# A decoder layer on one core: values product in quarters, state product as three fp32r matmuls, and another order on VectorE

### What is the reference?

```python
proj = xn @ w_in                                   # q, k, v, z, xbc, dt, gates
p = jnp.where(valid, jnp.exp(scores - m[..., None]), 0.0)      # band: own and previous block
denom = p.sum(axis=-1) + jnp.exp(sink - m)
probs = p / denom[..., None]
attn = jnp.einsum('bnhgqs,bnshd->bnqhgd', probs, vb) @ w_attn_o
xbc = silu(causal_dwconv(xbc, ssd_conv_w, ssd_conv_b))         # 4 taps
states = jnp.einsum('bclgn,bclgjp->bcgjpn', bc, xc * decay_states[..., None])
# h_new = h * chunk_decay + states;  y = (diagonal part + off-diagonal part + skip) * silu(z)
mix = (gate_a * attn + gate_s * (groupnorm(y) @ w_ssd_o)) @ w_out
h = x + mix;  h = h + gated_conv_mlp(rmsnorm(h));  out = rmsnorm(h)
```

### Which lines change?

- Values: each matmul becomes one of 64 keys by 64 queries of 4 heads (256 columns), and two quarters of the band that the mask leaves empty are not multiplied. The two key halves go into two banks (2 and 7): ScalarE copies bank 2 out, VectorE adds bank 7, and the split into high and low parts reads the sum.
- The scaling of the probabilities by 1/denominator goes from one VectorE instruction to four on ScalarE.
- The state product becomes three fp32r matmuls; ScalarE rounds both operands to their high parts and VectorE makes their remainders. The last chunk of a group no longer makes the scaled x that nothing reads.
- In convolution chunks VectorE's order is now taps, first half of the next weight remainder, ridden stages, second half, SiLU; it was whole remainder, ridden stages, taps, ridden stages, SiLU. The slots of attention move by up to a unit and the first decay load is one ScalarE slot later.

```diff
-    ("PE", "scores", 1), ("PE", "probs_t", 5), ("PE", "values", 7), ("ACT", "own_scores", 1),
-    ("ACT", "exponentials", 4), ("ACT", "attended_hi", 10),
-    ("DVE", "mask_and_max", 1), ("DVE", "probabilities", 4), ("DVE", "probs_t_masked", 7),
-    ("DVE", "attended_lo", 10))
+    ("PE", "scores", 1), ("PE", "probs_t", 6), ("PE", "values", 8), ("ACT", "own_scores", 1),
+    ("ACT", "exponentials", 4), ("ACT", "probabilities", 5), ("ACT", "attended_left", 11), ("ACT", "attended_hi", 12),
+    ("DVE", "mask_and_max", 1), ("DVE", "denominators", 4), ("DVE", "probs_t_masked", 8),
+    ("DVE", "attended_sum", 11), ("DVE", "attended_lo", 12))
...
-ATT_AT = (-4.5, -3.25, -2, -0.5, 1, 2.75, 4.5, 6.25, 8, 9.75, 11.5, 13, 14.25, 15.5, 16.75, 18)
+ATT_AT = (-4.5, -3.25, -2, -0.75, 0.75, 2.5, 4.25, 6, 7.75, 9.25, 11, 12.5, 13.75, 15, 16.25, 17.5)
...
+        if _n == 0 and _w == "load_decay":
+            _v = -6
...
+                    elif what == "attended_left":
+                        if n % 2:
+                            eng.wait_ge(a_pv, n // 2 + 1)
+                            A.activation(att[:, :, :, :].rearrange("p h j q -> p (h j q)"), PS[:, 2, :],
+                                         ACT.Copy).then_inc(a_left, 1)
+                    elif what == "probabilities":
+                        eng.wait_ge(a_rd, n + 1)
+                        for j in range(GQ):
+                            ins = A.activation(Pr[:, n % 2, j, :], Pr[:, n % 2, j, :], ACT.Identity,
+                                               scale=rden[:, n % 2, j:j + 1])
+                        ins.then_inc(a_pr, 1)
...
+                        if n % NT < NT - 1:
+                            A.activation(b_hi[:, :], PS[:, 3, 0:P], ACT.Copy)
                         A.activation(bncb[:, :], PS[:, 3, 0:2 * P], ACT.Copy).then_inc(d_bcs, 1)
+                    elif what == "decayed_hi":
+                        if n % NT < NT - 1:
+                            eng.wait_ge(d_xcd, (NT - 1) * (n // NT) + n % NT + 1)
+                            A.activation(xcd_hi[:, :], xcd_of[n // 8][:, :], ACT.Copy).then_inc(d_xh, 1)
...
-                        V.tensor_tensor(Pr[:, k, :, :], Pr[:, k, :, :], bcast(rden[:, k, :], GQ, P),
-                                        ALU.mult).then_inc(a_pr, 1)
...
+                    elif what == "attended_sum":
+                        if n % 2:
+                            eng.wait_ge(a_left, n // 2 + 1)
+                            av = att[:, :, :, :].rearrange("p h j q -> p (h j q)")
+                            V.tensor_tensor(av, av, PS[:, 7, :], ALU.add).then_inc(a_sum, 1)
...
+                    elif what == "decayed_lo":
+                        if cc < NT - 1:
+                            eng.wait_ge(d_bcs, n + 1)
+                            V.tensor_tensor(b_lo[:, :], bncb[:, 0:P], f32(b_hi[:, :]), ALU.subtract).then_inc(d_bl, 1)
+                            eng.wait_ge(d_xh, (NT - 1) * g + cc + 1)
+                            V.tensor_tensor(xcd_lo_of[n // 8][:, :], xcd[:, :], f32(xcd_hi[:, :]),
+                                            ALU.subtract).then_inc(d_xl, 1)
...
-                elif 1 < c + 1 < len(CHUNKS) and c not in (AT[("out", 3)], AT[("up", 0)]):
+                elif 1 < c + 1 < len(CHUNKS) and c not in (AT[("out", 3)], AT[("up", 0)]) and kind not in ("bc", "xs"):
                     split(c + 1)
...
                 for u in range(2):
-                    rides(c, u, 0)
                     if kind not in ("bc", "xs"):
+                        rides(c, u, 0)
                         rides(c, u, 1)
...
+                        if u == 0:
+                            split(c + 1, part=(0,))
+                        rides(c, u, 0)
                         rides(c, u, 1)
+                        if u == 0:
+                            split(c + 1, part=(1,))
...
-                        take(7, a_ol, n // 2 + 1)
-                        for back in (1, 0) if b_ else (0,):
+                        take(2, a_left, n // 2 + 1)
+                        take(7, a_sum, n // 2 + 1)
+
+                        def part(keys, queries, back, start, stop):
+
                             for hh in range(2):
...
+                                ks, qs = slice(keys * HD, keys * HD + HD), slice(queries * HD, queries * HD + HD)
+                                probs = ptp_of[hh][ks, :, qs] if back else ptc[ks, hh, :, qs]
+                                ins = T.matmul(PS[hh * HD:(hh + 1) * HD, (2, 7)[keys],
+                                                  queries * GQ * HD:(queries + 1) * GQ * HD]
+                                               .rearrange("p (j q) -> p j q", j=GQ),
+                                               v[ks, b_ - back, (g + hh) * HD:(g + hh + 1) * HD],
+                                               probs, start=start, stop=stop)
+                            return ins
+
+                        if b_:
+                            part(0, 0, 1, True, False)
+                            part(1, 1, 1, True, False)
+                            part(0, 0, 0, False, True)
+                            part(1, 1, 0, False, True)
+                            part(0, 1, 0, True, True)
+                            ins = part(1, 0, 1, True, True)
+                        else:
+                            part(0, 0, 0, True, True)
+                            part(1, 1, 0, True, True)
+                            part(0, 1, 0, True, True)
+                            ins = part(1, 0, 0, True, True)
...
-                            T.matmul(PS[:, 6, :], bncb[:, 0:P], xcd[:, :], start=True, stop=True)
+                            three(PS[:, 6, :], (b_hi[:, :], b_lo[:, :]),
+                                  (xcd_hi[:, :], xcd_lo_of[n // 8][:, :]), True, True)
```

More of the change, by code:

```diff
@@ L113 @@
     ("ACT", "load_start_decay", 4), ("ACT", "bc_out", 1), ("ACT", "start_decay", 5),
-    ("ACT", "squares", 7), ("ACT", "clamp_0", -3), ("ACT", "clamp_1", -2), ("ACT", "decay", -1), ("DVE", "x_dt", 2),
-    ("DVE", "decayed_cb", 3), ("DVE", "new_state", 5), ("DVE", "gated_y", 5), ("POOL", "mask_cb", 0),
+    ("ACT", "squares", 7), ("ACT", "decayed_hi", 2), ("ACT", "clamp_0", -3), ("ACT", "clamp_1", -2), ("ACT", "decay", -1), ("DVE", "x_dt", 2),
+    ("DVE", "decayed_lo", 3), ("DVE", "decayed_cb", 3), ("DVE", "new_state", 5), ("DVE", "gated_y", 5), ("POOL", "mask_cb", 0),
     ("POOL", "x_skip_term", 1), ("POOL", "sum_tiles", 1))
@@ L215, in hybrid_layer @@
         Pr = sb("probs", [P, 2, GQ, P], 132)
+        att = sb("attended", [P, 2, GQ, HD], 136)
         ptc = sb("probs_t_cur", [P, 2, GQ, P], 138)
@@ L225, in hybrid_layer @@
         bncb = sb("b_nat_cb", [P, 2 * P], 182)
+        b_hi = sb("b_nat_hi", [P, P], 183.5, F32R)
+        b_lo = sb("b_nat_lo", [P, P], 182, F32R)
+        xcd_hi = sb("xdt_decayed_hi", [P, SEQ], 193.5, F32R)
+        xcd_lo_of = [sb(f"xdt_decayed_lo{i}", [P, SEQ], o, F32R) for i, o in enumerate((142, 174))]
         sq2 = sb("y_sq_sums", [P, NT, P], 203.5)
@@ L252, in hybrid_layer @@
         dt = sb("dt", [P, NT, NH], 199)
-        nacs = sb("neg_acs", [P, NT, NH], 199.5)
-        cdec = sb("chunk_decay", [P, NT, NH], 193.5)
+        cdec = sb("chunk_decay", [P, NT, NH], 199.5)
         dsk = sb("d_cols", [P, 16], 200.25)
@@ L337, in hybrid_layer @@
         a_df = sem("att_sinkdiff")
+        a_left, a_sum = sem("att_left"), sem("att_summed")
         a_tp, a_ptm, a_pv, a_oh, a_ol = [sem("att_" + s) for s in (
@@ L345, in hybrid_layer @@
              "x_skip", "st_scaled", "diag", "yoff", "yadd", "yskip", "y", "sq", "sq1", "sq2", "sum", "state")]
+        d_xh, d_bl, d_xl = sem("ssd_xcd_hi"), sem("ssd_b_lo"), sem("ssd_xcd_lo")
         g_bc = sem("gnorm_broadcast")
@@ L621, in rides @@
                         g, b = att_step(n)
-                        eng.wait_ge(a_pv, n // 2 + 1)
-                        A.activation(a_hi[:, (g // 2) * GQ:(g // 2) * GQ + GQ, b * P:(b + 1) * P],
-                                     PS[:, 7, :].rearrange("p (j q) -> p j q", j=GQ),
+                        eng.wait_ge(a_sum, n // 2 + 1)
+                        A.activation(a_hi[:, (g // 2) * GQ:(g // 2) * GQ + GQ, b * P:(b + 1) * P]
+                                     .rearrange("p j (h q) -> p h j q", h=2), att[:, :, :, :],
                                      ACT.Copy).then_inc(a_oh, 1)
@@ L664, in rides @@
                             eng.wait_ge(d_mm, n)
+                            eng.wait_ge(d_bl, (NT - 1) * (n // NT) + min(n % NT, NT - 1))
+                        if n % NT < NT - 1:
+                            A.activation(b_hi[:, :], PS[:, 3, 0:P], ACT.Copy)
                         A.activation(bncb[:, :], PS[:, 3, 0:2 * P], ACT.Copy).then_inc(d_bcs, 1)
+                    elif what == "decayed_hi":
+                        if n % NT < NT - 1:
+                            eng.wait_ge(d_xcd, (NT - 1) * (n // NT) + n % NT + 1)
```

(41 more changed lines are left out.)

### What does the profiler show before the change?

How to read it: one execution, slowest core, us unless ns; L and a number is a source line. 1 busy time by engine, 2 the same in 40 slices (tenths; PEclk the granted TensorE clock), 3 DMA queues, 4 the chain that set the end, 5 groups by cost and what they waited for, 6 DMA issues and landing times.

```text
span 1028.8 us, 13393 instructions
## 1 busy us (share of the span) xinstructions
PE 1019.6 (99%) x5095; PEld 832.2 (81%) x5095; DVE 642.0 (62%) x909; ACT 457.5 (44%) x818; POOL 69.4 (7%) x112
## 2 busy tenths in 40 slices
PE   9999999999999999999999999999999999999997
PEld 8887777777788888888888888898888888888886
DVE  7636999794476685985754544666666676641323
ACT  6344555454555545765533222544444444331233
POOL 0000000000231120122220100000000000000000
PEclk9999999999999999999999999999999999999999
DMA  7622221225556424445362743223232223332322
GB/s 219 123 85 82 83 62 63 83 83 120 159 133 162 133 72 137 140 127 153 100 205 82 266 143 108 77 82 113 91 122 82 82 85 119 93 128 87 95 69 82
DMA packets 123498, 116.48 MB, mean 113 GB/s; under 512 B 21342, under 2 KB 111782, under 8 KB 123447
## 3 DMA queue, kind: packets, MB, share of 16 engines
q1 hardware_dynamic: 95509, 94.74, 29.9%
q10 hardware_dynamic: 25346, 12.59, 5.2%
q0 software_dynamic: 2592, 8.46, 2.2%
HBM read 109.41 MB, written 6.36 MB: 113 GB/s over the span
## 4 chain that ended last, share of the span: by engine, by line
PE 89%; DVE 8%; ACT 2%; issue 1%; DMA 0%; SPq 0%; ACTq 0%; DVEq 0%
PE banks L1259 27%; PE banks L1260 27%; PE banks L1261 27%; DVE conv_acc L1207 3%; PE banks L1363 1%; DVE w_lo L856 1%; PE banks L1356 1%; PE banks L1331 1%; PE banks L1351 1%; PE banks L1339 1%; DMA w_raw<-in_w_in 0%; ACT probs L614 0%; PE banks L1321 0%; PE banks L1311 0%; ACT w_hi L576 0%
## 5 line engine op out<-in xcount | busy, mean ns | idle before, releaser
L856 DVE TENSOR_TENSOR w_lo<-w_raw,w_hi 128x1024 fp32r<-128x1024 f32 (+1 forms) x166 | 198.3, 1234 | 123.7 <-ACT w_hi L576 122.4
L576 ACT ACTIVATE w_hi<-w_raw 128x1024 fp32r<-128x1024 f32 (+1 forms) x166 | 164.1, 1037 | 109.2 <-PE banks L1261 107.9
L1259 PE MATMUL banks<-xn_hi,w_hi 128*128 128x512 f32 x528 | 211.5, 401 | 0.0
L1260 PE MATMUL banks<-xn_lo,w_hi 128*128 128x512 f32 x528 | 206.1, 390 | 0.0
L1261 PE MATMUL banks<-xn_hi,w_lo 128*128 128x512 f32 x528 | 206.0, 390 | 0.0
L1259 PE MATMUL banks<-hn_hi,w_hi 128*128 128x512 f32 (+1 forms) x376 | 141.3, 376 | 0.0
L1260 PE MATMUL banks<-hn_lo,w_hi 128*128 128x512 f32 (+1 forms) x376 | 141.2, 375 | 0.0
L1261 PE MATMUL banks<-hn_hi,w_lo 128*128 128x512 f32 (+1 forms) x376 | 141.2, 375 | 0.0
L1259 PEld LDWEIGHTS banks<-xn_hi,w_hi 128*128 128x128 f32 x528 | 99.1, 188 | 28.2 <-issue 8.5
L1261 PEld LDWEIGHTS banks<-xn_hi,w_lo 128*128 128x128 f32 x528 | 99.1, 188 | 21.4
L1260 PEld LDWEIGHTS banks<-xn_lo,w_hi 128*128 128x128 f32 x528 | 99.3, 188 | 19.0
(11 more groups left out here) (221 smaller groups left out, 1429.8 us busy)
## 6 DMA issues: line engine op xcount, KB each, us to landing
w_raw<-in_w_in SPq DMA_DIRECT2D x29, 1024.0 KB, 5.4
w_raw<-in_w_up SPq DMA_DIRECT2D x22, 1024.0 KB, 5.0
decay<-acs_scratch ACTq DMA_DIRECT2D x16, 512.0 KB, 5.9
w_raw<-in_w_ssd_o SPq DMA_DIRECT2D x8, 1024.0 KB, 5.3
w_raw<-in_w_down SPq DMA_DIRECT2D x8, 1024.0 KB, 5.0
w_raw<-in_w_in SPq DMA_DIRECT2D x16, 256.0 KB, 4.5
w_raw<-in_w_attn_o SPq DMA_DIRECT2D x16, 256.0 KB, 4.7
decay_off<-acs_scratch ACTq DMA_DIRECT2D x32, 128.0 KB, 3.6
```

What stands on the lines that cost most here:

```text
L576: A.activation(whi[:, c % 2, lo_:hi_], raw[:, c % 2, lo_:hi_], ACT.Copy).then_inc(w_rounded, 1)
L856: V.tensor_tensor(wlo[:, c % 2, lo_:hi_], raw[:, c % 2, lo_:hi_], f32(whi[:, c % 2, lo_:hi_]), ALU.subtract).then_inc(w_split, 1)
L1259: T.matmul(out_, w[0], m[0], start=first, stop=False)
L1260: T.matmul(out_, w[0], m[1], start=False, stop=False)
```

### What were the times without the change?

| | before |
|---|---|
| time, median of 3 runs | 1030.26 us (1030.12 to 1030.32) |
| profiled execution: its time, its span | 1030.5 us, 1028.8 us |
| TensorE (PE) busy | 1019.6 us (99%) |
| VectorE (DVE) busy | 642.0 us (62%) |
| ScalarE (ACT) busy | 457.5 us (44%) |
| chain that ended last | PE 89%, DVE 8%, ACT 2%, issue 1% |
| granted TensorE clock | 0.999 |

### What was expected?

TensorE was taken to bound the kernel (busy 99%), VectorE nearly level among the convolutions. Values 2.8 us and state product 2.2 us, with about 1 us gained by earlier taps and about 1 lost, sum to 5 us: 1025.2 us, range 1022.0 to 1028.8.

### Did it help?

The edit cost 2.7% of the run time.

| | before | after |
|---|---|---|
| time, median | 1030.29 us | 1058.03 us (1057.06 to 1059.28) |
| ratio | | 1.0269, interval 1.0252 to 1.0287 |
| profiled execution: its span | 1028.8 us | 1055.3 us |
| granted TensorE clock | 0.999 | 0.994 |
| TensorE busy | 1019.6 us | 1020.8 us |

A forecast was written before the change was run, and what follows sets the result against it.

The forecast's parts named there:

- taps ahead of other work free banks sooner: VectorE's new order in the convolution chunks: may recover about 1 us of TensorE's small waits.
- the later half of the weight remainder: Convolution chunks: second half of the weight remainder, now behind ridden stages, may cost about 1 us.
- a gain of 2.2 us: State product: 0.86 us becomes 0.68 us as three fp32r matmuls; 12 of them save 2.2 us.
- The price of the product: State product on TensorE: fp32r matmuls of 512 columns start 0.23 us apart, so three take 0.68 us.
- the SSD stretch, where it has room, pays for the remainders: VectorE's work on the state product's remainders falls in the SSD stretch, where it has room; no cost given.
- the size of the saving: Values product, pairs with a previous block: 1.87 us becomes 1.4 us, saving 0.47 us in each of six, 2.8 us.
- It gets lighter in the attention stretch: VectorE in the attention stretch: loses 16 scalings of 0.69 us and gains eight sums of that size.
- The other side: Convolution chunks: later remainder and longer route make TensorE wait 0.5 us in each of 12, 1031.3 us; slower, chance 0.08.

### Why was the prediction wrong?

The prediction was 1025.2 us with a range of 1022.0 to 1028.8; the kernel took 1058.03 us.

**The main cause is VectorE's new order in the convolution chunks.** With the old order put back and all else of the change kept, the kernel took 1042.48 us, 15.6 us less; with the new order alone on the kernel before, it took 1055.38 us against 1030.51, 24.9 us more. The prediction gave this step a gain of about 1 us ("taps ahead of other work free banks sooner") and a loss of about the same for the later half of the weight remainder, which cancel. This is the step that failed, the term with by far the largest error: at nothing in the sum, it measured 15.6 us or more. It rests on the idea that taps put first run earlier. VectorE's taps can't start before ScalarE has made the first tap, and VectorE's waits for it grew from 3.0 to 34.4 us. Formerly the weight remainder and a part of the ridden stages were done in that time. Now they stand behind that wait, and behind the taps themselves, and TensorE needs them. With the whole weight remainder put ahead of the taps again the kernel took 1046.52 us, so 11.5 us of the 15.6 go with the remainder's place and 4.0 us with that of the ridden stages. This split holds inside the change. With the new order alone on the kernel before, TensorE waited 11.6 us for the scaled probabilities, a ridden stage, and 1.0 us for the remainder.

**The second cause is the state product's new path, a loss where a gain of 2.2 us was forecast.** On the kernel before, with nothing else changed but two lighter steps of VectorE and where some buffers lie, it gave 1039.38 us, 8.9 us slower. The price of the product was right: three matmuls start 0.23 us apart, so 0.68 us in place of 0.86 us. But "the SSD stretch, where it has room, pays for the remainders" put the hand-overs at nothing. The product's operands now go from VectorE to ScalarE, back to VectorE and then to TensorE. Between 260 and 380 us TensorE had no idle time. In the last convolutions (400 to 480 us) ScalarE waits for the scaled x that it has to round, its weight rounding slips, and TensorE waited 8.6 us in three waits for the state's remainders. That it is the place of the rounding in ScalarE's queue that costs, rather than the remainders as such, was read from the timelines and not tried by itself. The Trainium skill, "TensorE: Matmul & The Clock Gate", section "Architectural detail: the array is 16× 32×32, not 1× 128×128", says that ScalarE and VectorE are strict FIFO; the trace of this run agrees: ScalarE stood 1.99 us before the rounding of the scaled x, and the weight rounding that came next but one ran at 416.85 us, where the kernel before had it at 415.10 us with no such wait ahead of it.

**The values part: the size of the saving was right, what it brings was not.** A pair takes 1.5 us instead of 1.87, near the 1.4 us that was estimated. With the values part alone, in the old order and with the old state product, the kernel took 1032.53 us, 2.1 us slower than before, not 2.8 us faster. Its profiled execution, one of the shortest at 1030.95 us, shows where the saving went: TensorE was idle for 2.8 us between 110 and 180 us in it, against 0.8 us before, nearly all of it in one wait for a bank that a convolution had not freed, and for 0.8 us between 180 and 260 us, against none. What lengthened the other executions, up to 1035.33 us, no trace shows. "It gets lighter in the attention stretch" was true of VectorE's busy time, but the scaling became 1.26 us on ScalarE, in the queue that also rounds the weights. Under the new order the scaling costs more than the whole values part does here: put back on VectorE there, it brought the kernel from 1058.03 to 1052.55 us. Which of the values part's pieces (the scaling, ScalarE's copy of the first of the two banks, the moved slots) makes its own 2.1 us was not separated.

**The parts don't add.** Alone, order, state product and values cost 24.9, 8.9 and 2.1 us, 35.9 us in sum; together they cost 27.7. State product and values under the old order nearly add, 12.0 us against 11.0. It is the order that costs less on top of the other two. That all three delay the same chain from ScalarE by VectorE to TensorE is a likely reason, but it was not tried.

**The other side was named, with far too small a size.** The prediction's strongest counter-case was that the later remainder and the longer route make TensorE wait 0.5 us in each of 12 convolution chunks, 1031.3 us, and slower had a chance of 0.08. Its mechanism is in part what happened: after the change TensorE waited 7.8 us for the weight remainder and 13.1 us for the state's remainders. The ridden stages behind the taps were not in it. TensorE was idle for 26.9 us in the attention and the convolutions between 110 and 480 us, against 1.1 us before, over four times the 6 us that the counter-case used. The prediction gives no source for its 0.5 us; the nearest number in it is the 0.42 us that TensorE lost in a window of the old order, and that says nothing on an order that puts work behind a wait. The kernel before could have given a warning: ahead of the convolution taps at 419.59 us VectorE was done with the scaled x at 415.82 us (415.14 + 0.68), and ScalarE's first tap was done at 418.93 us (418.17 + 0.76). With the taps next in its order VectorE would have stood for an estimated 3.1 us there; as it was, it spent most of that time on a weight remainder of 2.36 us.

### What carries over to other kernels?

Before moving an instruction to the front of an in-order engine's program, look at when its input arrives: an engine that is busy for 7.82 of 8 us has no time to stand, and all that is put behind the wait inherits it. An engine's busy share says nothing on an operand that now passes through two more queues; count the hand-overs, and ask what stands behind each wait in the queue that is entered. A saving of 0.2 to 0.4 us on TensorE is worth it only if nothing feeding the product gets later than TensorE reaches it.

### What did the runs show of the hardware that was not expected?

An idle TensorE paid twice. Late in its wait of 5.65 us for the state's remainders, which ended at 436.90 us, the granted clock fell to 0.50, which is 1.2 GHz of 2.4, and it stayed there for the first 3 us of work after it (windows of after: TensorE busy, clock, DMA share, GB/s):

```profile
432.00:434.00 2.00, 0.00 (x0) 1.00 0.35 98
434.00:436.00 2.00, 0.00 (x0) 0.62 0.72 135
436.00:438.00 2.00, 1.10 (x3) 0.50 0.13 35
438.00:440.00 2.00, 2.00 (x16) 0.50 0.00 0
440.00:442.00 2.00, 2.00 (x14) 0.68 0.82 221
442.00:444.00 2.00, 2.00 (x11) 1.00 0.87 307
...
438.45 1.98 PE L1425 MATMUL banks<-decay,xdt 128*64 128x128 f32 x16
```

The 16 records of the diagonal product took 1.98 us here and 1.09 us at 421.08 us in the kernel before, at full clock. From the state product's start to the next projection matmul it was 4.64 us here (436.90 to 441.54) and 2.72 us there (420.13 to 422.85), although the state product had become the shorter one. That is one reason why TensorE's busy time did not fall with the shorter products. In the kernel before the granted clock was 1.00 from 110 to 260 and from 380 to 480 us. The Trainium skill's "TensorE: Matmul & The Clock Gate", section "What's actually happening", names these two levels and calls the lower one the idle state; the rows agree.
